# A two-layer hybrid trunk on eight cores: front loads in another order, a tenth weight place, and a new order of small work on VectorE

## What was changed

It has six parts. At the front, the first part of the positions is loaded ahead of the ninth conditioning row, the vectors ahead of the seventh; the second and third weight loads wait for the fourteenth row, the third part of the positions for a weight load; scale and shift are finished per channel as the sums come in, and of the eight first activations six are issued by ScalarE between the sums and two by VectorE. A tenth weight place lies in a corner of `big` that is free until the gating values reach it; the tenth load of each pass (the last of the value weights) always goes there. The spatial sums (`bs`) are computed ahead of convolution step (4, 0) instead of after all of them, with the loads and the zeroing that they need brought forward. The offsets of several VectorE steps grow, and a mixing buffer is waited for by semaphore. The ladder works in turns of two (channel, part) pairs, channel by channel, where it took both channels of a part together, and it is spaced to end earlier. The later conditioning rows begin after the first ladder.

```diff
--- before.py
+++ after.py
@@ -35,7 +35,7 @@
 HIST = 108
-PE_START = 48.0
+PE_START = 42.0
 SQ_ON_VECTOR = tuple(range(24))
@@ -121,6 +121,10 @@
+SPARE = NW + NROW
+H0_SPLIT = 6
+
+
 def is_own(l, run):
@@ -168,16 +172,16 @@
     allowed_mix = list(range(NW))
-    stamp = {p: p - 100 for p in range(NW + NROW)}
+    stamp = {p: p - 100 for p in range(SPARE + 1)}
     held = {}
-    loads = {p: 0 for p in range(NW + NROW)}
+    loads = {p: 0 for p in range(SPARE + 1)}
     place, nth, before = {}, {}, {}
...
             early = [q for q in wide if q not in (NW, NW + 1)]
-            p = min(wide if i >= WIDE_AT + 6 else early if i >= WIDE_AT else allowed_mix, key=lambda q: stamp[q])
+            p = SPARE if i == 9 else min(wide if i >= WIDE_AT + 6 else early if i >= WIDE_AT else allowed_mix, key=lambda q: stamp[q])
             count += 1
@@ -401,6 +405,7 @@
         lent = [big[:, 8 * TT + 2 * ROWE * i:8 * TT + 2 * ROWE * (i + 1)].bitcast(F32) for i in range(3)]
+        spare = big[:, 8 * TT + 6 * ROWE:8 * TT + 6 * ROWE + SLOT]
         tok = big[:, 16 * TT:16 * TT + 9 * D].rearrange("p (b f) -> p b f", b=9)
@@ -416,6 +421,8 @@
             p = PLACE[l, run, i]
+            if p == SPARE:
+                return spare
             ap = wsl[:, p, :] if p < NW else rows[:, p - NW, 0:SLOT // 2]
@@ -429,6 +436,8 @@
                     e.wait_ge("hv", k)
+                elif s == 0 and k >= H0_SPLIT:
+                    e.wait_ge("h0v", s, k)
                 else:
@@ -524,7 +533,17 @@
+                def spatial_rows():
+                    for hh in range(2):
+                        b, was = take(("bs",) + g + (hh,), ("bsb",) + g + (hh,))
+                        p.wait_ge(*was)
+                        p.wait_ge("wz", l)
+                        p.wait_ge("ones")
+                        end(mm(PS[:, b, 0:512], ones[:], wsT[:, l, 4 * hh:4 * hh + 4, :].rearrange("p a b -> p (a b)"), True, True, 512), "bs", l, run, hh)
+
                 for kind, a, s in mix_steps(l, run):
+                    if kind == "A" and (a, s) == (4, 0):
+                        spatial_rows()
                     if kind == "A":
@@ -544,13 +563,6 @@
                         group_done()
-
-                for hh in range(2):
-                    b, was = take(("bs",) + g + (hh,), ("bsb",) + g + (hh,))
-                    p.wait_ge(*was)
-                    p.wait_ge("wz", l)
-                    p.wait_ge("ones")
-                    end(mm(PS[:, b, 0:512], ones[:], wsT[:, l, 4 * hh:4 * hh + 4, :].rearrange("p a b -> p (a b)"), True, True, 512), "bs", l, run, hh)
@@ -658,7 +670,7 @@
                 ks = list(range(16, 40))
-                t0, t1 = T("pz", l, 0, 6, 0) + 4.0, T("py", l, 0, 2 * PAIRS[-2] + 1, 2, 2) - 4.0
+                t0, t1 = T("py", l, 0, 2 * PAIRS[0], 2, 0), T("py", l, 0, 2 * PAIRS[-2] + 1, 2, 2) - 4.0
                 return [((l, k), t0 + (n + 0.5) * (t1 - t0) / len(ks)) for n, k in enumerate(ks)]
@@ -714,7 +726,9 @@
                     a.e.activation(out=w, in_=w, func=AF.Identity, bias=0.0, scale=1.0, accum_out=ada[:, 0, k:k + 1]).then_inc(*log.sig("asum", 0, k))
-                for c in range(8):
+                    if i >= 11:
+                        h0(0, i - 11)
+                for c in range(5, H0_SPLIT):
                     h0(0, c)
@@ -939,6 +953,12 @@
+            def first_scale(c):
+                v.wait_ge("vecs")
+                v.wait_ge("asum", 0, c)
+                stt(der[:, 0, 0, c:c + 1], ada[:, 0, 8 + c:9 + c], 1.0, V(0, V_BADA + 8 + c), ALU.add, ALU.add)
+                tt(der[:, 0, 1, c:c + 1], ada[:, 0, c:c + 1], V(0, V_BADA + c), ALU.add).then_inc(*log.sig("der0", c))
+
             def start():
@@ -949,11 +969,14 @@
                     tt(w, w, crow[:], ALU.mult).then_inc(*log.sig("dot", 0, k))
-                v.wait_ge("vecs")
-                for c in range(8):
-                    v.wait_ge("asum", 0, c)
-                    stt(der[:, 0, 0, c:c + 1], ada[:, 0, 8 + c:9 + c], 1.0, V(0, V_BADA + 8 + c), ALU.add, ALU.add)
-                    tt(der[:, 0, 1, c:c + 1], ada[:, 0, c:c + 1], V(0, V_BADA + c), ALU.add).then_inc(*log.sig("der0", c))
+                    if i >= 9:
+                        first_scale(i - 9)
+                first_scale(7)
+                for c in range(H0_SPLIT, 8):
+                    lo, hi = XB[0]
+                    v.wait_ge("x0_0")
+                    v.wait_ge("der0", c)
+                    ts(hT[:, c, lo:hi], xT[:, c, lo:hi], der[:, 0, 0, c:c + 1], ALU.mult, der[:, 0, 1, c:c + 1], ALU.add).then_inc(*log.sig("h0v", 0, c))
                 for l in range(DEPTH):
@@ -969,11 +992,10 @@
-            def spatial_zero():
-                yield T("zb", 0, 0, 1, 0) + 30.0
-                for l in range(DEPTH):
-                    v.wait_ge("wsT%d" % l)
-                    v.e.memset(wsT[64:128, l, :, 0:64], 0.0).then_inc(*log.sig("wz", l))
+            def spatial_zero(l):
+                yield T("bs", 0, 0, 0) + (20.0 if l else -3.0)
+                v.wait_ge("wsT%d" % l)
+                v.e.memset(wsT[64:128, l, :, 0:64], 0.0).then_inc(*log.sig("wz", l))
@@ -1004,19 +1026,19 @@
                     stt(row[:, at + e0:at + hi], bank("zc", *key)[:, 0:n], V(l, V_BIN + 8 + c), z[:, 0:n], ALU.add, ALU.mult).then_inc(*log.sig("prod", *key))
-                yield T("zc", *key) + 1.6
+                yield T("zc", *key) + 1.9
                 cv = seg("cv", *key)
...
                 stt(cv[:, 0:m], row[:, at + lo - 1:at + hi - 1], V(l, V_CONVA + 8 + c), cv[:, 0:m], ALU.mult, ALU.add).then_inc(*log.sig("cv1", *key))
-                yield T("zc", *key) + 2.2
+                yield T("zc", *key) + 2.8
                 v.wait_ge("cv1", *key)
...
                     cp(prodcar[:, l, c, :], row[:, at + TT - 2:at + TT]).then_inc(*log.sig("pcar", l, c))
-                yield max(T("zc", *key) + 2.8, T("zb", *key) + 0.1)
+                yield max(T("zc", *key) + 3.6, T("zb", *key) + 0.1)
                 v.wait_ge("cv2", *key)
@@ -1065,7 +1087,9 @@
                 yield T("mix", *key) + 0.1
-                i, _was = mx_ring.take(key, None)
+                i, was = mx_ring.take(key, ("preB",) + key)
+                if was is not None:
+                    v.wait_ge(*was)
                 mx = segs[:, i, :]
@@ -1082,7 +1106,7 @@
                 ins.then_inc(*log.sig("mx", *key))
-                yield max(T("mix", *key) + 0.9, T("zb", l, run, 7, 2) + 2.0)
+                yield max(T("mix", *key) + 1.6, T("zb", l, run, 7, 2) + 2.0)
                 if gg == 0:
@@ -1109,18 +1133,16 @@
                 win = POOL_W[jp]
-                t0 = T("pz", l, run, 2 * jp + 1, 0) + 0.8
-                if jp == PAIRS[-1]:
-                    t1 = T("py", l, run, 2 * jp, 1, 0)
-                else:
-                    t1 = T("py", l, run, 2 * jp, 1, 2)
+                turns = [(ci, s) for ci in range(2) for s in range(3)]
+                t0 = T("pz", l, run, 2 * jp, 1) + 0.8
+                t1 = T("py", l, run, 2 * jp, 1, 0)
                 step = (t1 - t0) / (6.0 * (jp + 2))
-                yield T("pz", l, run, 2 * jp, 0) + 0.2
                 for ci in range(2):
+                    yield T("pz", l, run, 2 * jp + ci, 0) + 0.2 - 3.0 * ci
                     c = 2 * jp + ci
...
                     if jp != PAIRS[0]:
-                        v.wait_ge("dt", l, run, jp + 1, 2, ci)
+                        v.wait_ge("dt", l, run, jp + 1, 2, 1)
                     else:
@@ -1128,39 +1150,42 @@
                 m = 0
-                for s, (lo, hi) in enumerate(parts):
-                    n = hi - lo
-                    x0 = at + lo
-                    d = segs[:, 5 + s, :].bitcast(BF16)
+                for two in (turns[0:2], turns[2:4], turns[4:6]):
+                    ready = max(T("pz", l, run, 2 * jp + ci, s) for ci, s in two) + 0.7
                     for lev in range(jp + 1):
...
                         need = win - 2 * sh
-                        for ci in range(2):
-                            yield t0 + m * step
+                        for k, (ci, s) in enumerate(two):
+                            yield max(ready, t0 + m * step)
                             m += 1
                             c = 2 * jp + ci
+                            lo, hi = parts[s]
+                            n, x0 = hi - lo, at + lo
                             q = rows[:, ci, :]
-                            bufs = [lns[:, 2 * ci, :], lns[:, 2 * ci + 1, :]]
+                            bufs = [lns[:, 2 * k, :], lns[:, 2 * k + 1, :]]
                             o, p = bufs[lev % 2], bufs[(lev + 1) % 2]
...
                                     ts(w, w, mask[:, 0:1], ALU.mult).then_inc(*log.sig("qc", l, run, c))
-                                if s == 0:
+                                if s == 0 or (own and s == 1):
                                     v.wait_ge("qc", l, run, c)
-                                else:
```

(62 more changed lines are left out.)

## What the kernel has to compute

```python
c_act = jax.nn.silu(c)
for l in range(DEPTH):                                  # 2 layers, D_MODEL 1024, SEQ 4096, BATCH 4
    ada = (c_act @ w_ada[l] + b_ada[l])[:, None, :]
    sh1, sc1, gt1, sh2, sc2, gt2 = jnp.split(ada, 6, axis=-1)
    h = x * (1.0 + sc1) + sh1
    z = h @ w_in[l] + b_in[l]
    zb, zc, zx, zu, zv, zp, zg = jnp.split(z, split_points, axis=-1)
    y_a = (zb * causal_dwconv(zc * zx, conv_a[l])) @ w_a_out[l]
    y_b = spatial_gating(jax.nn.gelu(zu), jax.nn.gelu(zv), ln_v_g[l], ln_v_b[l],
                         w_spatial[l], b_spatial[l]) @ w_b_out[l]
    y_c = multiscale_pool(zp, w_pool[l], pool_scale[l])  # trailing means of 2, 4, 8, 16 positions, minus identity, then a map
    g_a, g_b, g_c = jnp.split(jax.nn.sigmoid(zg), 3, axis=-1)
    merged = g_a * y_a + g_b * y_b + g_c * y_c
    x = layer_norm(ALPHA * x + gt1 * (merged @ w_o[l]), ln1_g[l], ln1_b[l])
    h = x * (1.0 + sc2) + sh2
    up_a, up_g = jnp.split(h @ w_up[l] + b_up[l], 2, axis=-1)        # 2816 wide each
    f = jax.nn.gelu(causal_dwconv(up_a, conv_ffn[l]) + conv_ffn_b[l]) * up_g
    x = layer_norm(ALPHA * x + gt2 * (f @ w_down[l]), ln2_g[l], ln2_b[l])
```

## Where the time went without the edit

| | |
|---|---|
| time, median of 3 runs | 2472.89 us (2471.31 to 2473.01) |
| profiled execution: its time | 2473.5 us |
| profiled execution: span of the slowest core (6) | 2472.0 us |
| spans of the 8 cores | 2459.0 to 2472.0 us |
| TensorE matmul busy | 2378.3 us, 96% |
| VectorE busy | 1837.0 us, 74% |
| ScalarE busy | 1326.5 us, 54% |
| GpSimd busy | 195.8 us, 8% |
| share of TensorE in the chain that ended last | 70% |

### Profiler output for the unedited kernel

One profiled execution on the slowest core, in us unless ns is written; L12 is line 12 of the kernel. 1 busy time (PEld: TensorE's weight loads), 2 busy tenths in 40 slices (PEclk: granted clock), 3 DMA queues, 4 the chain that ended last, 5 costly groups with the idle time before them and its releaser, 6 DMA issues.

```text
span 2472.0 us, 49498 instructions; the slowest of 8 cores (2459.0 to 2472.0 us)
## 1 busy us (share of the span) xinstructions
PE 2378.3 (96%) x15872; PEld 1535.5 (62%) x15872; DVE 1837.0 (74%) x3644; ACT 1326.5 (54%) x2465; POOL 195.8 (8%) x365
## 2 busy tenths in 40 slices
PE   1999999999999999999999999999999999999997
PEld 0656666666666666666665666666666566666665
DVE  4678768986778887987678855897666885588756
ACT  4434546895433555897443333588633333458844
POOL 0110000000001000010001000000000100100000
PEclk9999999999999999999999999999999999999999
DMA  9737764583426773475393735245415174544411
GB/s 262 119 73 158 169 158 73 125 193 72 78 52 131 169 179 78 86 143 111 89 186 78 143 62 102 50 76 100 69 18 103 34 133 74 97 72 88 73 26 70
DMA packets 79437, 257.65 MB, mean 104 GB/s; under 512 B 9040, under 2 KB 21328, under 8 KB 79184
## 3 DMA queue, kind: packets, MB, share of 16 engines
q0 software_dynamic: 46944, 170.41, 40.9%
q1 hardware_dynamic: 32240, 84.07, 10.5%
HBM read 416.39 MB, written 8.46 MB: 172 GB/s over the span
## 4 chain that ended last, share of the span: by engine, by line
PE 70%; DVE 11%; issue 7%; ACT 6%; DMA 3%; SPq 1%; DVEq 1%; POOL 0%; ACTq 0%; POOLq 0%
PE PS L481 70%; DVE segs L932 5%; ACT segs L707 3%; DVE big L932 1%; DMA wsl<-wstream 1%; SPq L1425 1%; ACT L707 1%; DMA xT<-xs 1%; DVE rows L929 1%; DVE stat L1038 1%; ACT rows L707 1%; DVE lns L929 1%; DMA rows<-wada 1%; DVEq L274 1%; DVE xT L932 1%
## 5 line engine op out<-in xcount | busy, mean ns | idle before, releaser
L481 PE MATMUL PS<-hT,wsl 128*128 128x362 bf16 (+9 forms) x9312 | 1467.3, 312 | 65.2 <-ACT hT L707 49.6
L481 PEld LDWEIGHTS PS<-hT,wsl 128*128 128x128 bf16 x9312 | 903.3, 98 | 540.8 <-issue 79.4
L481 PE MATMUL PS<-big,wsl 128*128 128x298 bf16 (+6 forms) x3264 | 521.2, 311 | 0.0
L481 PEld LDWEIGHTS PS<-big,wsl 128*128 128x128 bf16 x3264 | 319.2, 98 | 164.1 <-issue 1.3
L932 DVE SCALAR_TENSOR_TENSOR segs<-segs,vecs_s 128x362 f32<-128x362 f32 (+5 forms) x528 | 305.5, 579 | 37.3 <-ACT segs L707 4.1
L707 ACT ACTIVATE segs<-PS,vecs_s 128x364 f32<-128x364 f32 (+14 forms) x456 | 247.0, 542 | 136.6 <-PE PS L481 115.4
L932 DVE SCALAR_TENSOR_TENSOR big<-PS,vecs_s,segs 128x362 bf16<-128x362 f32 (+13 forms) x444 | 253.8, 578 | 87.4 <-PE PS L481 66.5
L707 ACT ACTIVATE segs<-segs,vecs_s 128x298 f32<-128x298 f32 (+5 forms) x528 | 295.4, 579 | 39.4 <-DVE segs L932 16.6
L707 ACT ACTIVATE segs<-PS,hb 128x362 f32<-128x362 f32 (+6 forms) x288 | 156.1, 549 | 286.9 <-PE PS L481 253.4
L1367 POOL DMA_DIRECT2D wsl<-wstream x278 | 150.7, 545 | 1741.3 <-PE PS L481 1651.9
L932 DVE SCALAR_TENSOR_TENSOR segs<-segs,PS 128x362 f32<-128x362 f32 (+6 forms) x288 | 147.8, 515 | 147.5 <-PE PS L481 109.7
(11 more groups left out here) (93 smaller groups left out, 1664.4 us busy)
## 6 DMA issues: line engine op xcount, KB each, us to landing
wsl<-wstream POOLq DMA_DIRECT2D x278, 512.0 KB, 7.7
rows<-wada SPq DMA_DIRECT2D x83, 512.0 KB, 5.9
rows<-wstream POOLq DMA_DIRECT2D x46, 512.0 KB, 7.1
big<-wada SPq DMA_DIRECT2D x13, 512.0 KB, 21.6
rows<-xs SPq DMA_DIRECT2D x8, 576.0 KB, 3.6
rows<-wpool SPq DMA_DIRECT2D x8, 512.0 KB, 13.6
xT<-xs SPq DMA_DIRECT2D x2, 1448.0 KB, 32.7
rows<-bv SPq DMA_DIRECT2D x4, 512.0 KB, 7.3
```

The costliest lines, as they stand in the source:

```text
L481: return p.e.matmul(out, lhsT, rhs, start=start, stop=stop)
```

## Expected

TensorE was taken to bound the kernel, busy 2378.3 of 2472.0 us. Terms 5.5 + 9 + 3 + 1 = 18.5 us off, less some 1.5 for new waits, gave 17 off: 2456 us, range 2446 to 2466.

## Timing with the edit

Run time went down by 0.55%.

| | before | after |
|---|---|---|
| time, median | 2472.89 us | 2458.4 us |
| ratio | | 0.9945, 95% interval 0.9933 to 0.9958 |
| spans of the 8 cores, profiled | 2459.0 to 2472.0 us | 2454.1 to 2456.6 us |
| TensorE busy, slowest core | 2378.3 us | 2374.9 us |

The change takes 14.5 us off. All cores now end within 2.5 us of each other, where they lay 13 us apart.

The account below looks back on a forecast made before the run.

Parts of the forecast that it names:

- the front: Start of the kernel: earlier positions and activations remove 3.5 us and some 4 of 5.0, less 2 for late weight loads; 5.5 net.
- VectorE's spacing with the spatial sums: VectorE's order and wider step spacing: counted as 1 us off, with the order moving small waits both ways.
- the tenth place: Weight loads hold TensorE 9.3 us; loading early was to take 7 us of waits and 2 of slow restart, 9 off.
- the trailing means: Means hold TensorE 2.26 us and slow eight matmuls behind; a start per channel, with conditioning rows moved, was to take 3 us.
- New waits: Waits that the change itself adds, place not named: some 1.5 us taken back from the gain.
- The rival: Denser means delay products freeing TensorE's banks, 16 groups at 1.5 us each, ending at 2480 us; slower was given 0.04.

## Afterwards

### Why the prediction was right, and where its steps were not

The prediction was 2456 us (2446 to 2466), 17 us off; measured were 2458.4 us and 14.5 off. The total was right, but of its steps one (the front) had the wrong sign, one (VectorE's spacing with the spatial sums) was several times too small, and the tenth place, the trailing means and the end of the kernel were off by some us each.

**Main cause.** Two parts carry most of the change. The wider spacing of VectorE's steps: putting it back cost the changed kernel 8.3 us, and alone it brought 4.5. And the tenth weight place: alone it brought 6.3 us, and taking it out cost 3. Both together took the kernel before from 2472.8 to 2462.4 us. The kernel with every part but the new front took 2455.18 us, so the other order of the spatial sums and the trailing means together take some 7 us more, and the new front gives 3 of them back.

**The spacing was counted as 1 us, together with the spatial sums.** VectorE issues its steps in one fixed order. With the old offsets a convolution step stood at the head while ScalarE had not yet made its input, and what TensorE's banks waited for stood behind it: VectorE idled 53.7 us before these steps with the old spacing, 46.6 of them put down to ScalarE, and 41.3 with the new. (What stood behind the head is read from the order of issue, not from a row.) In all four profiles with the old offsets this idle time is 50.8 to 53.7 us, in all seven with the new ones 39.4 to 41.9. TensorE's waits for such products from 100 to 790 us were 5.4 us and 0.8. The page before had the rows:

```profile
L932 DVE SCALAR_TENSOR_TENSOR segs<-big,vecs_s,segs 128x364 f32<-128x364 f32 (+6 forms) x168 | 97.5, 580 | 50.8 <-ACT segs L707 44.2
...
L929 DVE TENSOR_TENSOR big<-segs 128x384 bf16<-128x384 f32 (+11 forms) x192 | 100.0, 521 | 29.5 <-DVE segs L932 27.3
```

The prediction looked at TensorE's few waits and not at how close VectorE's queue was to holding it up. The order of the spatial sums was too small in the forecast as well: with the spacing and the place in, it takes about 1 us off the mixing matmuls of each of the four passes (a pass is one run through one layer; 33.0 to 32.0 us in the third). With the place but the old spacing it took 0.7 us in passes 3 and 4 and nothing in pass 2.

**The tenth place was forecast at 9 us.** The mechanism held: the 4.86 us wait and the slow stretch went on every core, and the stretch between the first value block and the first mixing matmul shrank from 77 to 84 us to 74. But alone it gave back about 3 us in the next stretch, where TensorE then waited for VectorE (34.1 to 34.9 us for the mixing matmuls instead of 31.6 to 33.2). A removed wait lets the next slowest engine show. With the spacing added, the mixing matmuls of that pass took 31.8 us again, and the loss was gone.

**The front was forecast to give 5.5 us and costs 3.** This is the step with the wrong sign. With the front of before and all else changed, the kernel took 2455.18 us. The first matmul did come at 38.6 us instead of 49.6, but the forecast priced the start and not what TensorE needs 48 matmuls later: the second part of the positions, which now shares the transfers with four weight loads issued from 38 to 44 us and lands at 57.3 to 60.4 us. With two of these loads held back it lands at 53.8 to 55.2 us. TensorE then idles in pieces, on core 0 5.5 us of them for that part, and the granted clock is at the lower level of 1.2 GHz (0.50) from 60 to 68 us; with the front of before it stays at 1.00 there. The first value block starts at 97.2 to 100.0 us, before at 94.3 to 96.8. With the two loads held back the third part came only at 73 to 78 us (63.5 to 72.5 in the changed kernel), the first value block began at 99.2 to 104.7 us, and nothing was gained: on core 0 the DMA engines are busy all the time from 36 to 56 us (share 0.98 to 1.02), and of the orders tried each only chose who waits. The Trainium skill, page "DMA: Bandwidth & Descriptors", section "Issuing engines are not separate DMA queues", says that transfers started by different engines run on the same 16 DMA engines and interleave; that agrees with this delay.

**The trailing means were forecast at 3 us.** With the trailing means back in their old order, and all else changed, the kernel took 2460.35 us, 2 us more, which the times do not separate from noise. But the traces show the mechanism, and more than the forecast: where a wait of 2.0 to 2.2 us for the means is back, with its slow stretch, the core ends its last matmul 5.4 to 5.9 us after the cores beside it that have no such wait (2446.2 and 2446.7 against 2440.8 us); 0.8 to 1.5 us of that stand ahead of the means. The end of the kernel hides most of it, as the next part shows.

**New waits were put at 1.5 us and are 3.4, in a place not looked at.** One profiled execution of each kernel, in us ("latest" is the core that ends its last matmul last):

| kernel | last matmul, latest core | span, slowest core |
|---|---|---|
| before | 2459.9 | 2472.0 |
| after | 2441.1 | 2456.6 |
| after, front of before | 2439.7 | 2453.8 |
| after, nine weight places | 2446.5 | 2459.2 |
| after, trailing means of before (cores 0 to 3) | 2446.7 | 2458.8 |
| after, spacing of before | 2449.6 | 2464.6 |

So at TensorE's end the change had gained 18.8 us, and the parts are worth more there than in the whole time (the place 5.4 us, the means up to 5.6). From the end of TensorE's last matmul to the end of the span the slowest core took 12.1 us before (2459.9 to 2472.0) and 15.5 after (2441.1 to 2456.6). The last four stores (315 KB each) land after 2.6 us in the median before and 6.0 after. What differs is that the cores now end together, pair by pair. Stores of a pair, start and median landing, in us:

| kernel | cores | last stores issued | landing |
|---|---|---|---|
| before | 6 / 7 | 2465.9–2469.1 / 2455.1–2458.3 | 2.6 / 2.5 |
| after | 0 / 1 | 2447.0–2450.3 / 2446.5–2449.8 | 6.0 / 5.7 |
| spacing alone | 0 / 1 | 2449.4–2452.7 / 2459.0–2462.3 | 2.5 / 2.6 |
| after, nine places | 2 / 3 | 2448.3–2451.5 / 2450.7–2453.9 | 3.5 / 5.3 |
| after, nine places | 4 / 5 | 2445.0–2448.2 / 2451.0–2454.2 | 2.5 / 2.5 |

With the spacing alone, cores 0, 3, 5 and 6, one of each pair, issued these stores within 1.1 us of each other and still landed in 2.5 to 2.9 us. It is the pair that collides, not the chip. The Trainium skill, page "HBM Reference", section "Specifications (TRN2)", says that the two cores of a pair share one memory domain's bandwidth; the table agrees in kind. It also gives each about 358 GB/s when both are streaming, and that was not reached here: from 2450 to 2452 us cores 0 and 1 moved 175 and 178 GB/s, where core 6 before, storing alone, moved 290 to 320. Cores are set beside each other here by the time since their own start, which the traces do not tie together more closely. So the near hit of the total is in part luck and rests on errors that cancel: 7 us or so too little for the spacing and some 4 for the spatial sums, against 8.5 too much for the front, 3 to 6 for the tenth place and 2 for the end of the stores. Each of these was measured beside other parts, so they do not add up to the last us.

The rival, that the denser means would hold TensorE's banks and end at 2480 us, did not come about: the stretch from the first to the last product of the means is 175.2 to 176.9 us after in pass 1 (before 176.0 to 180.8) and 176.0 in pass 4 (before 176.0 to 176.1).

### What to carry to other kernels

When TensorE bounds a kernel, read the idle time of the next busiest engine by what it waits for: an in-order queue whose head waits for a third engine is worth reordering even where TensorE's own waits look small. Price a front by everything that is needed in its first tens of us, and not by its first matmul; where transfers filled the whole stretch, as here, two new orders only moved the wait, and a start in pieces with a wait of some 4 us in it cost clock as well. Expect part of a removed wait to come back in the next stage, and at the end when cores that share memory finish together; so judge a part also by when TensorE's last matmul ends, and not by the whole time alone.

### What the runs showed of the hardware that was not expected

- The last four stores of a core, 315 KB each, land in 2.5 to 2.9 us in the median while the other core of the pair is silent, and in 5.5 to 6.6 us when both store at once (all eight cores of the changed kernel).
- TensorE, started by single matmuls with idle times of 1.2 us between them and later one of 4.2 us, shows a granted clock of 1.00 up to 56 us, then half (0.50) from 60 to 68 us, and 0.83 from 68 to 72 us (core 0 of the changed kernel). The Trainium skill, page "TensorE: Matmul & The Clock Gate", section "Wait — 56ns, not 53.3ns?", gives its rate at the lower level as N divided by 1.2 GHz from start to start, by estimate 0.32 us for 384 columns; the twelve 384-column matmuls from 45.28 us on, which took 4.01 us or 0.33 each, agree with it though the granted clock reads 1.00 there. The next sixteen took 2.76 us, 0.17 each.
